# Reordering the head of an expert's body: turned rows and absent banks between the first gate and up products

## The edit

TensorE's program: the X fills (real or only signalled) move from behind the first up product to between the first gate and up products. In a one-piece body the second gate product ("g", 1, 0) moves ahead of the signals of the absent pieces' banks of group 0. VectorE copies the X banks before its first product of gate and up. The banks and their order stay as they were.

```diff
             def expert(e, pieces):
 
                 hidden(e, pieces, "g", 0, 0)
-                hidden(e, pieces, "u", 0, 0)
                 for i in (1, 2):
                     if i < len(pieces):
                         turn_rows(e, i, e)
                     else:
                         for q in range(2):
                             pe.sem_inc(moe_fill(("X", i, q), e)[1], 1)
+                hidden(e, pieces, "u", 0, 0)
+                if len(pieces) == 1:
+                    hidden(e, pieces, "g", 1, 0)
                 for i in (1, 2):
                     hidden(e, pieces, "g", 0, i)
                     hidden(e, pieces, "u", 0, i)
                 for j in range(1, HC):
                     for i in range(NPIECE):
-                        hidden(e, pieces, "g", j, i)
+                        if (j, i) != (1, 0) or len(pieces) > 1:
+                            hidden(e, pieces, "g", j, i)
                     turn_act(e, pieces, j - 1)
                     for i in range(NPIECE):
                         hidden(e, pieces, "u", j, i)
...
             for e in range(NE):
-                product(0, 0, e)
                 for i in (1, 2):
                     rows_turned(i, e)
+                product(0, 0, e)
                 for i in (1, 2):
                     product(0, i, e)
```

## The computation

```python
def moe_swiglu(h, w_router, wg, wu, wd):
    ...
    top_logit, top_e = lax.top_k(logits, TOP_K)
    gates = jax.nn.softmax(top_logit, axis=-1)
    ...
    def expert_block(args):
        xb, e = args
        return (jax.nn.silu(xb @ wg[e]) * (xb @ wu[e])) @ wd[e]

    out = lax.map(expert_block, (buf.reshape(n_blocks, MOE_BLOCK, shp[-1]), block_e)).reshape(n_rows, shp[-1])
    y = jnp.zeros_like(t).at[tok_sorted].add(out[dest] * gate_sorted[:, None].astype(t.dtype))
    return y.reshape(shp)
```

## Where the time went without the edit

| | before |
|---|---|
| median of 3 runs | 1989.07 us (1984.12 to 1990.62) |
| profiled execution: its time, its span | 1972.62 us, 1970.8 us |
| granted TensorE clock, mean | 0.982 |
| PE busy | 1860.1 us (94%) |
| PEld, DVE, ACT, POOL busy | 1218.8, 436.3, 395.6, 125.2 us |
| chain that ended last | PE 88%, DMA 4%, DVE 3%, issue 2%, SPq 2% |

### One profiled run, no edit

One profiled execution on the slowest core, in us unless ns is written; L12 is line 12 of the kernel. 1 busy time (PEld: TensorE's weight loads), 2 busy tenths in 40 slices (PEclk: granted clock), 3 DMA queues, 4 the chain that ended last, 5 costly groups with the idle time before them and its releaser, 6 DMA issues.

```text
span 1970.8 us, 30272 instructions
## 1 busy us (share of the span) xinstructions
PE 1860.1 (94%) x13091; PEld 1218.8 (62%) x13091; DVE 436.3 (22%) x976; ACT 395.6 (20%) x890; POOL 125.2 (6%) x123
## 2 busy tenths in 40 slices
PE   6999999999999999998988999989999899999994
PEld 3554656875555688554785453658644356979783
DVE  2640346120000010256333010210012111111131
ACT  2221237010000000354221110311113121212120
POOL 0000111000000000000002000120011102020202
PEclk9999999999999999999989999999999999999997
DMA  8723146255541233334164556997679999999994
GB/s 306 260 104 114 57 155 209 86 171 171 171 149 52 89 121 128 129 110 155 64 252 172 200 192 200 357 387 268 221 259 391 385 330 304 365 353 369 343 388 149
DMA packets 234137, 427.87 MB, mean 217 GB/s; under 512 B 17694, under 2 KB 88701, under 8 KB 233678
## 3 DMA queue, kind: packets, MB, share of 16 engines
q1 hardware_dynamic: 218496, 411.65, 59.2%
q0 software_dynamic: 11360, 12.43, 1.9%
q10 hardware_dynamic: 4142, 1.72, 0.3%
HBM read 427.34 MB, written 29.00 MB: 232 GB/s over the span
## 4 chain that ended last, share of the span: by engine, by line
PE 88%; DMA 4%; DVE 3%; issue 2%; SPq 2%; ACT 1%; POOL 0%; DVEq 0%; POOLq 0%; ACTq 0%
PE bank L1049 25%; PE bank L806 12%; PE bank L565 11%; PE bank L1177 6%; PE bank L1142 6%; PE bank L826 6%; PE bank L612 4%; PE bank L1080 2%; PE bank L677 2%; PE bank L471 2%; DMA ring<-in_moe_w_gate_dram 2%; SPq L2384 2%; DMA ring<-in_w_mod_dram 1%; PE bank L869 1%; PE bank L529 1%
## 5 line engine op out<-in xcount | busy, mean ns | idle before, releaser
L1049 PE MATMUL bank<-ring,HTXN 128*32 128x384 f32 (+3 forms) x3104 | 285.1, 397 | 17.0 <-issue 11.8
L1049 PEld LDWEIGHTS bank<-ring,HTXN 128*32 128x32 f32 (+2 forms) x3104 | 206.8, 121 | 88.9 <-issue 67.3
L806 PE MATMUL bank<-HTXN,ring 128*128 128x384 f32 x704 | 230.6, 489 | 2.6 <-DVE HTXN L1670 2.6
L1049 PE MATMUL bank<-arena,HTXN 128*32 128x384 f32 (+3 forms) x2336 | 223.6, 394 | 9.3 <-issue 6.2
L1258 ACT ACTIVATE arena<-bank 128x512 f32<-128x512 f32 (+2 forms) x295 | 133.5, 520 | 401.6 <-PE bank L1177 116.8
L1049 PEld LDWEIGHTS bank<-arena,HTXN 128*32 128x32 f32 (+2 forms) x2336 | 157.7, 122 | 69.4 <-issue 50.7
L806 PEld LDWEIGHTS bank<-HTXN,ring 128*128 128x128 f32 x704 | 133.9, 191 | 98.9 <-issue 8.4
L2158 DVE TENSOR_TENSOR arena<-arena,bank 128x512 f32<-128x512 f32 x120 | 76.7, 683 | 483.2 <-PE bank L1049 483.2
L565 PE MATMUL bank<-ring,HTXN 128*128 128x512 f32 (+4 forms) x528 | 153.0, 452 | 1.0 <-DVE HTXN L1992 1.0
L1598 ACT ACTIVATE arena<-bank 128x512 f32<-128x512 f32 x120 | 65.0, 598 | 372.1 <-PE bank L1049 370.9
L565 PEld LDWEIGHTS bank<-ring,HTXN 128*128 128x128 f32 x528 | 96.2, 190 | 57.1 <-issue 47.2
(11 more groups left out here) (329 smaller groups left out, 1658.5 us busy)
## 6 DMA issues: line engine op xcount, KB each, us to landing
ring<-in_moe_w_up_dram SPq DMA_DIRECT2D x53, 1024.0 KB, 9.1
ring<-in_moe_w_gate_dram SPq DMA_DIRECT2D x49, 1024.0 KB, 8.9
ring<-in_w_mod_dram SPq DMA_DIRECT2D x24, 2048.0 KB, 9.5
ring<-in_moe_w_down_dram SPq DMA_DIRECT2D x48, 1024.0 KB, 7.2
arena<-in_moe_w_down_dram SPq DMA_DIRECT2D x40, 1024.0 KB, 7.3
arena<-in_moe_w_gate_dram SPq DMA_DIRECT2D x39, 1024.0 KB, 7.9
arena<-in_moe_w_up_dram SPq DMA_DIRECT2D x35, 1024.0 KB, 7.6
ring<-in_w_in_dram SPq DMA_DIRECT2D x10, 2048.0 KB, 11.7
```

What stands on the lines that cost most here:

```text
L806: last = mm(bank[:, 0:TOK], w[:, k, m * P:(m + 1) * P], HT[:, k, :], start=(k == 0), stop=(k == KT - 1))
L1049: last = mm(bank[row:row + rows_, col:col + cn], xe[:, i, k, at:at + rows_], wt[:, c0:c0 + cn], start=(k == 0 and col == 0), stop=(k == KT ...
```

## Measured

The kernel needs nearly the same time, 0.47% less.

| | before | after |
|---|---|---|
| median | 1987.74 us (6 runs, 1984.12 to 1990.62) | 1976.12 us (6 runs, 1969.18 to 1981.70) |
| ratio, 95% interval | | 0.9953 [0.9934, 0.9972] |
| profiled execution | 1972.62 us | 1979.88 us |
| six waits for VectorE's product, two for its copies | 6.6 us, 1.8 us | none, none |

The change made the kernel 0.47% faster, about 9.3 us (0.0047 of 1987.74 us), with an interval of 5.6 to 13.1 us. The medians of the two sets lie 11.6 us apart, which is inside that interval. The two profiled executions stand the other way round than the medians: that of before is faster than each of its timed runs, that of after slower than its median. So the waits and bodies of the two profiles are compared here, and not their spans.

What follows compares the result with a forecast made beforehand. The prediction took TensorE to bound the expert stage. Four waits of 1.1 us plus two of 0.9 us gave a gain of 6.2 us and a forecast of 1983.0 us, in a range of 1976 to 1989.

Steps and rivals of the forecast that it cites:

- The forecast that no new wait arises: Next up product after absent pieces' signals: TensorE's queue signals about 2.3 us early, covering ScalarE's 0.6 and VectorE's 0.69 us passes.
- The forecast that the 64-row bodies lose their share: Both 64-row bodies: the next body starts when weights land, so the 1.1 us saved in each is lost there.
- The doubt about the 96-row bodies: 96-row bodies: their DMA share of 1.01 may take a little of the 6.2 us gain.
- The fear that the first expert's rows come too late: First expert's head: gather lands late, turning about 7 us earlier waits, one-piece waits merely move; about 1996 us, slower 0.05.
- 6.2 us forecast: Expert stage: gain left from removed VectorE waits, four one-piece waits of 1.1 us plus two two-piece waits of 0.9 us.

## Looking back

### Why the prediction was right in its direction, and how far its size held

**The main cause.** The change removed eight waits of TensorE for VectorE in the expert stage, six of about 1.1 us for the first gate-and-up product and two of 0.9 us for copied rows, 8.4 us together, and no wait for VectorE came up elsewhere. With the new order kept and only the six waits put back, the kernel took 1.0001 of the time before [0.9988, 1.0015], against 0.9953 [0.9934, 0.9972] for the change: the wait is the cause, not the order. With the old order in the one-piece bodies and the wait made longer (about 2.05 us in five of the six bodies, 6.1 us in the sixth), the kernel was 0.35% slower than before [0.20%, 0.51%]. The forecast of 1983.0 us gave "faster by over 0.3%" about an even chance (0.49), so the direction was no sure call; the median came out at 1976.12 us, at the edge of the stated 1976 to 1989. The forecast had started from 1989.07 us, the median of three runs, where six runs of the same kernel gave 1987.74.

**The forecast that no new wait arises: right.** The step was that TensorE's queue raises the absent pieces' signals over 2 us before its matmuls end, so that ScalarE and VectorE have drained those banks in time. In the trace after, the absent pieces' SiLU starts about 2.2 us before the second gate product ends, VectorE's last product of the group ends at 1241.48, and the next up product starts at 1242.10 right behind the transposes. No wait for VectorE is left in the expert stage.

**The forecast that the 64-row bodies lose their share: right.** The step was that these two bodies end when weights land, so that 1.1 us less at their heads buys nothing. They kept their 70 and 74 us, with the DMA share at 1.00. In one of them 1.1 us of waiting for VectorE before became 0.9 us more of waiting for weights after. The experiment: two added waits, about 4.1 us in each 64-row body, left the ratio at 0.9965 [0.9950, 0.9979] beside the change's 0.9953, where 8.2 us of paid waiting would have brought it to 0.9994. In one detail the step was not right: in the profiles before and after, the body behind each of the two did not start when the weights landed but about 4 us later, with and without the change.

**The doubt about the 96-row bodies: unfounded.** The forecast held that their DMA share of 1.01 might take a little of the gain. Two added waits in each of the three 96-row bodies, 14 us in all, brought the ratio to 1.0060 [1.0038, 1.0082]: these bodies pay for a wait of TensorE in full.

**The fear that the first expert's rows come too late: unfounded.** The turning, about 7 us earlier than before, followed its gate product without a gap.

**The size: 6.2 us forecast, 9.3 us measured, and the surplus is not shown.** The sum was four times 1.1 plus two times 0.9, with each wait at its own length. The measured gain has an interval of 5.6 to 13.1 us, and the sum lies within it. A wait can cost TensorE more than it lasts: behind a 2.05 us wait a product of 96 matmuls took 7.11 us instead of 5.45, at a mean granted clock of 0.77, so part of it ran at 1.2 GHz. The page "TensorE: Matmul & The Clock Gate" of the Trainium skill, section "Part 1: The HAM clock gate", says that the half-rate state is the default and that activity releases it; the trace agrees, in that the clock was at 1.00 up to the end of that 2.05 us wait, lower in part of the product behind it, and at 1.00 again from 1680 us on. But the waits that the change removed were shorter, and the profile of before shows no such loss behind them: in the products right behind all six waits of 1.1 us the granted clock was 1.00, and so it was over the whole of its three 96-row bodies (columns as above, the clock ahead of the DMA share):

```profile
1658.00:1753.30 95.30, 92.91 (x1599) 80.21 (x1601) 14.26 (x24) 20.05 (x41) 10.93 (x11) 1.00 0.99 352
1753.30:1848.50 95.20, 92.90 (x1600) 80.21 (x1595) 14.28 (x24) 20.34 (x42) 9.95 (x10) 1.00 1.01 362
1848.50:1945.60 97.10, 91.74 (x1587) 80.02 (x1578) 21.89 (x35) 19.94 (x41) 13.91 (x14) 1.00 0.89 328
```

The mean granted clock over timed runs does not settle it either. It was 0.978 with the added waits in the 96-row bodies (7 runs), 0.9772 with the lengthened wait (8 runs), 0.9795 for the kernel before (31 runs, taken beside the experiments and not beside the change) and 0.9825 with the change (6 runs); but it was 0.9801 (12 runs) with the added waits in the 64-row bodies, a kernel as fast as the change. Whether anything beyond the 6.2 us is real stays open.

**What the one profile would have said wrongly.** By spans, the profiled execution after was 7.3 us slower (1978.1 against 1970.8 us). The loss stands in the three 96-row bodies: 98.1, 97.5 and 100.6 us from head to head or end, against 95.2, 95.2 and 97.3. At their heads the matmuls are broken up by short gaps that the profile calls "issue". The change is not their cause, for the kernel that keeps the old order in the one-piece bodies has them too, in the same place:

```profile
1669.43 2.20 PE L1049 MATMUL bank<-arena,HTXN 128*32 128x384 f32 x35 [0.75 <-issue]
```

and its first two 96-row bodies took 97.1 and 97.7 us. It is the profile of before that is free of them in the first two of these bodies, and that execution was also 11.5 us faster than the fastest of the six timed runs of that kernel. Two profiles that both have the gaps compare better: with the new order in the one-piece bodies alone the three 96-row bodies took 295.9 us and the 128-row body 116.8 us, with the new order throughout and the wait put back 298.9 and 117.9 us. Single executions differ by such amounts too, so this fits a cost of about 1 us for each body and does not prove it. What the gaps are the traces do not show.

### What to carry to other kernels

A bank that is only signalled still takes its turn: where a branch-free engine stands behind every absent piece, put real work of the waiting engine between a fill and the wait that hangs on its drain, and check by the queue's lead over the array that the wait is gone and not moved. Before counting such a wait as a gain, ask of each body what its end hangs on: in the bodies that wait for weights 1.1 us at the head bought nothing, in those bound by TensorE it bought about its length, as far as the intervals tell. And when a gain is half a per cent, put the wait back alone, and make it longer: that told cause from coincidence here, which two single profiles could not.

### What was not expected of the hardware

Short waits of TensorE, of 2 us, could bring the granted clock down for part of the product behind them (0.77 on average, 7.11 us for 5.45 us of matmuls), but not every time: the first 96-row body of the run with 14 us of waits kept 1.00, the next two had 0.98 and 0.97. A longer pause cost more. With the change the first 96 matmuls behind the first 64-row body took 8.68 us at a mean granted clock of 0.68, and with the added waits in the 64-row bodies, where that pause is missing, 5.62 us at 1.00:

```profile
1301.11 8.68 PE L1049 MATMUL bank<-ring,HTXN 128*32 128x384 f32 x96 [4.74 <-issue]
1301.83 5.62 PE L1049 MATMUL bank<-ring,HTXN 128*32 128x384 f32 x96
```

And a change of body after a wait for weights had two lengths. In the kernels before and after, TensorE started about 4 us after the gate weights had landed (1297.10 to 1301.11 us after the change); with the new order in the one-piece bodies alone it started 0.14 us after:

```profile
1279.64 20.08 DMA ring<-in_moe_w_gate_dram
1299.72 0.14 issue
1299.86 10.17 PE bank L1049 x90
```

The traces point to the program's own code. Each of the eight profiles has two such changes, one behind each 64-row body. In the twelve where TensorE was idle for 2.0 to 4.9 us, the last 16 KB transfer of the queue that the DMA view calls "instruction" ended 1.7 to 1.9 us before the first matmul; in the four where it was idle for at most 0.9 us, it had ended 3.8 to 4.5 us before. That TensorE waited there for instructions is argued from these times; no run tests it, and why the transfer came late in the twelve stays open. The pause does not go with the waits studied here: the kernels before and after both have it at both places.
